# A hybrid linear-attention and softmax-attention layer on 8 cores: the shift tile first in the shared projections, and the inverse root of the second norm applied after the up products

**Profile.** One profiled execution on the slowest core, in us unless ns is written; L12 is line 12 of the kernel. 1 busy time (PEld: TensorE's weight loads), 2 busy tenths in 40 slices (PEclk: granted clock), 3 DMA queues, 4 the chain that ended last, 5 costly groups with the idle time before them and its releaser, 6 DMA issues. The chain is left out here.

```text
span 964.6 us, 15508 instructions; the slowest of 8 cores (935.8 to 964.6 us)
## 1 busy us (share of the span) xinstructions
PE 807.0 (84%) x5052; PEld 713.6 (74%) x5052; DVE 466.6 (48%) x822; ACT 394.1 (41%) x669; POOL 218.5 (23%) x201
## 2 busy tenths in 40 slices
PE   3648989999999868787885699995689999998995
PEld 1347888888888767566773477773678999998995
DVE  1063357876666464142445556643435454543442
ACT  1265565434532343350211367783426434433331
POOL 0023354443432000110132058884000000000000
PEclk9999999888888775687895679998787999999997
DMA  8971378555453322734244900000522544443441
GB/s 245 333 252 54 100 213 216 158 155 157 119 127 89 94 88 56 232 119 157 98 170 143 298 1 1 1 1 0 165 103 88 173 154 159 171 148 108 163 151 50
DMA packets 49341, 128.07 MB, mean 133 GB/s; under 512 B 6512, under 2 KB 32112, under 8 KB 40816
## 3 DMA queue, kind: packets, MB, share of 16 engines
q1 hardware_dynamic: 48032, 126.84, 42.5%
q10 hardware_dynamic: 1232, 0.24, 0.2%
HBM read 117.11 MB, written 9.96 MB: 132 GB/s over the span
## 5 line engine op out<-in xcount | busy, mean ns | idle before, releaser
L224 DVE TENSOR_TENSOR w_lo<-stage,w_hi 128x2048 fp32r<-128x2048 f32 (+1 forms) x44 | 90.0, 2050 | 70.7 <-ACT w_hi L218 70.7
L218 ACT ACTIVATE w_hi<-stage 128x2048 fp32r<-128x2048 f32 (+1 forms) x44 | 75.5, 1720 | 110.2 <-PE f_p L84 110.2
L82 PE MATMUL f_p<-f_h_hi,w_hi 128*128 128x288 f32 x352 | 105.9, 301 | 3.8 <-DVE f_h_lo L1946 3.4
L83 PE MATMUL f_p<-f_h_lo,w_hi 128*128 128x288 f32 x352 | 105.5, 300 | 0.0
L84 PE MATMUL f_p<-f_h_hi,w_lo 128*128 128x288 f32 x352 | 105.4, 299 | 0.0
L1612 POOL TENSOR_TENSOR t_tlo<-t_prob,t_thi 128x1024 fp32r<-128x1024 f32 (+1 forms) x38 | 87.3, 2312 | 54.7 <-ACT t_thi L1645 54.7
L82 PEld LDWEIGHTS f_p<-f_h_hi,w_hi 128*128 128x128 f32 x352 | 67.6, 192 | 5.8 <-issue 5.8
L1978 POOL TENSOR_TENSOR f_rs<-f_ms,neg_half 128x1 f32<-128x1 f32 (+1 forms) x6 | 3.2, 548 | 287.9 <-DVE f_ms L1923 287.9
L83 PEld LDWEIGHTS f_p<-f_h_lo,w_hi 128*128 128x128 f32 x352 | 67.8, 193 | 0.0
L84 PEld LDWEIGHTS f_p<-f_h_hi,w_lo 128*128 128x128 f32 x352 | 67.7, 192 | 0.0
L1660 DVE TENSOR_REDUCE t_mx<-t_pm 128x1 f32<-128x512 f32 x64 | 42.9, 688 | 36.8 <-PE t_pm L1727 35.8
(11 more groups left out here) (375 smaller groups left out, 2223.0 us busy)
## 6 DMA issues: line engine op xcount, KB each, us to landing
stage<-up_units SPq DMA_DIRECT2D x22, 1024.0 KB, 4.9
stage<-ada_units SPq DMA_DIRECT2D x13, 1024.0 KB, 6.1
stage<-down_units SPq DMA_DIRECT2D x16, 704.0 KB, 4.1
a_xs<-x_rows SPq DMA_DIRECT2D x18, 512.0 KB, 4.9
a_x<-x_tiles SPq DMA_DIRECT2D x18, 512.0 KB, 4.8
a_xm<-x_rows SPq DMA_DIRECT2D x14, 512.0 KB, 6.2
first_units<-ada_units SPq DMA_DIRECT2D x6, 1024.0 KB, 23.7
stage<-in_units SPq DMA_DIRECT2D x5, 1024.0 KB, 10.9
```

The source lines that it names most:

```text
L82: pe.matmul(out, ah, bh, start=first, stop=False, skip_group_check=skip)
L83: pe.matmul(out, ah, bl, start=False, stop=False, skip_group_check=skip)
L218: act.activation(ring_at(g, u, g.w_hi), staged(g, u), ACT.Copy).then_inc(g.s.w_hi, 1)
L224: dve.tensor_tensor(ring_at(g, u, g.w_lo), staged(g, u), ring_at(g, u, g.w_hi).bitcast(F32), ALU.subtract).then_inc(g.s.w_lo, 1)
```

**Starting point.**

| | value |
|---|---|
| median of 3 runs | 965.42 us (963.89 to 965.73) |
| the profiled execution | 966.36 us, span of its slowest core 964.6 us |
| spans of the 8 cores | 935.8 to 964.6 us, granted clock 0.909 to 0.870 |
| busy in the slowest core | TensorE 807.0 us (84%), VectorE 466.6, ScalarE 394.1, GpSimd 218.5 |
| 0 to 25, 25 to 50 us | DMA share 0.87 and 1.01, 246 and 335 GB/s, TensorE busy 7.7 and 15.2 us |
| 50 to 75 us | TensorE busy 13.2 of 25 us; 75 to 150: 68.8 of 75 |
| 150 to 300 us | TensorE busy 140.1 of 150 us at a granted clock of 0.81 to 0.87 |
| 650 to 675, 675 to 700 us | TensorE busy 13.5 and 17.4 us, granted clock 0.85 and 0.74 |
| 700 to 725, 725 to 750 us | TensorE busy 18.7 and 24.5 us, granted clock 0.81 and 0.79 |
| 800 to 850 us | TensorE busy 50.0 us, 380 products, granted clock 1.00; VectorE 24.9, ScalarE 21.3 |

**Task.**

```python
def rms_norm(x, g):
    return x * rsqrt(mean(x * x, axis=-1) + EPS) * g

def modulate(h, shift, scale):
    return h * (1.0 + scale) + shift

def block(x, cond, ...):
    sh1, sc1, g1, sh2, sc2, g2 = adaln_params(cond, ada_w, ada_b)   # silu(cond) @ ada_w + ada_b
    h = modulate(rms_norm(x, n1), sh1, sc1)
    out, k, v, s_f, s_b = mixer(h, ...)          # GLA heads and attention heads, then @ w_out
    x = x + g1 * out
    h = modulate(rms_norm(x, n2), sh2, sc2)
    x = x + g2 * ((silu(h @ w1) * (h @ w3)) @ w2)
    return x, k, v, s_f, s_b
# D_MODEL 1024, D_FF 2816, 2048 latent tokens (modulated by c), 256 context tokens (by c_ctx)
# y = rms_norm(x, final_g); keys, values and states are outputs too; all in float32
```

**Modification.** Shared projections: the shift tile is first in the order of tiles. The modulation's units 0 to 3 (the shift) are loaded first, then the first key and value unit and the low-rank unit, then units 4 to 7 with the gate keys' unit between them; the shift tile is projected while the last modulation units come in. The own and context tiles' shift and scale move from ScalarE (8 activations a tile) to VectorE (8 tensor_scalar a tile). Attention: in the last latent unit VectorE makes both parts of the first four tiles of the mixer's output and of the first output unit, which has buffers of its own. Feed-forward: the up products take x1 times the factor, without the inverse root, and two more columns, which hold the shift of latent and context rows; VectorE multiplies the products by the inverse root, and the shift's products are added as a bias, in silu's activation and in the gating. Row sums, root and its spreading run beside the first up unit. At the end one power serves all three row groups, GpSimd makes two of the eight output tiles, and the output goes out by two queues.

```diff
+HEAD_UNITS = [("ada", 0), ("ada", 1), ("ada", 2), ("ada", 3), ("in", 0), ("lr", 0), ("ada", 4), ("ada", 5), ("in", 1), ("ada", 6), ("ada", 7)]
+HEAD_SLOTS = (0, 1, 2, 3, 0, 1, 4, 5, 2, 6, 7, 5, 6)
...
-    order = [("ada", n) for n in range(ADA_FIRST)]
-    order += [("in", 0), ("lr", 0), ("in", 1), ("in", 2), ("in", 3)]
+    order = HEAD_UNITS + [("in", 2), ("in", 3)]
...
 def ring_at(g, u, part):
+    if u == LATE_UNITS[0]:
+        return g.first_out[part is g.w_lo][:, :]
...
-SEQ = [0, 1, N_LAT, N_LAT + 1, None] + list(range(N_OWN, N_LAT))
+SEQ = [None, 0, 1, N_LAT, N_LAT + 1] + list(range(N_OWN, N_LAT))
 NQ = len(SEQ)
-BIAS_AT = SEQ.index(None)
+BIAS_AT = 0
+N_KEPT = N_OWN + N_CTX
...
-                load_xs(0)
-                load_x(0)
-                for n in range(ADA_FIRST):
+                for n, u in enumerate(HEAD_UNITS):
                     load_unit(sp, g, n)
-                load_xs(1)
-                load_x(1)
-                for n in range(ADA_FIRST, ADA_FIRST + SHARED + 2):
+                    if u == ("in", 1):
+                        load_xs(1)
+                        load_x(1)
+                for n in range(len(HEAD_UNITS), ADA_FIRST + SHARED):
+                    load_unit(sp, g, n)
+                load_xs(2)
+                load_x(2)
+                load_xs(3)
+                for n in range(ADA_FIRST + SHARED, ADA_FIRST + SHARED + 2):
                     load_unit(sp, g, n)
...
+                def high_of(q):
+                    slot = x[:, q % X_SLOTS]
+                    if is_kept(q):
+                        act.wait_ge(s.w_lo, 3)
+                        act.wait_ge(s.h, nth(q))
+                    else:
+                        act.wait_ge(s.xn, nth(q))
+                    need(act, s.proj_b, q - 1)
+                    need(act, s.proj_v, min(q - 2, N_KEPT))
+                    act.activation(high(q), slot, ACT.Copy).then_inc(s.h_hi, 1)
+
+                for n in range(4):
+                    ada_out(n)
+                weights_high(0)
+                weights_high(1)
+                ada_out(4)
+                act.wait_ge(s.xb, 1)
+                act.activation(high(BIAS_AT), x[:, BIAS_AT], ACT.Copy).then_inc(s.h_hi, 1)
+                ada_out(5)
+                weights_high(2)
+                square(1)
+                act.wait_ge(s.proj_a, 1)
+                act.activation(bias[:, 0:W_A], p_a[:, 0:W_A], ACT.Copy).then_inc(s.kv_out, 1)
+                spread_out(1)
+                ada_out(6)
+                ada_out(7)
+                high_of(1)
+                square(2)
+                act.wait_ge(s.proj_b, 1)
+                act.activation(bias[:, W_A:W_AB], p_b[:, 0:GK], ACT.Copy).then_inc(s.kg_out, 1)
...
-                    if (q := at(1, anyone)) is not None:
-
-                        slot = x[:, q % X_SLOTS]
-                        if is_kept(q):
-                            c = int(SEQ[q] >= N_LAT)
-                            act.wait_ge(s.factor, 1)
-                            act.wait_ge(s.xn, q + 1)
-                            for k in range(KC):
-                                last = act.activation(slot[:, k, :], slot[:, k, :], ACT.Identity, bias=shift_of(g, 0, c, k), scale=factor_of(g, 0, c, k))
-                            last.then_inc(s.h, 1)
-                            act.wait_ge(s.h, q + 1)
-                        elif is_outside(q):
-                            act.wait_ge(s.xn, nth(q))
-                        else:
-                            act.wait_ge(s.xb, 1)
-                        need(act, s.proj_b, q - 1)
-                        need(act, s.proj_v, min(q - 1, BIAS_AT))
-                        act.activation(high(q), slot, ACT.Copy).then_inc(s.h_hi, 1)
+                    if (q := at(1)) is not None and q > 1:
...
+                ada_bias(dve, g, 0, 4)
+                dve.wait_ge(s.mod, 4)
+                dve.tensor_copy(x[:, BIAS_AT], bc(g.mod[:, 0:KC, 0], 2, P)).then_inc(s.xb, 1)
+                weights_low(0)
+                weights_low(1)
+                dve.wait_ge(s.h_hi, 1)
+                dve.tensor_tensor(lower(BIAS_AT), x[:, BIAS_AT], high(BIAS_AT).bitcast(F32), ALU.subtract).then_inc(s.h_lo, 1)
+                weights_low(2)
+                mean_square(1)
+                diagonal(1)
+                ada_bias(dve, g, 4, 4)
+                dve.wait_ge(s.mod, ADA_FIRST)
+                modulation(dve, g, 0, g.n_gain[:, 0, :])
+
...
+                def modulated(q):
+                    c, slot = int(SEQ[q] >= N_LAT), x[:, q % X_SLOTS]
+                    dve.wait_ge(s.factor, 1)
+                    dve.wait_ge(s.xn, nth(q))
+                    for k in range(KC):
+                        last = dve.tensor_scalar(slot[:, k, :], slot[:, k, :], factor_of(g, 0, c, k), shift_of(g, 0, c, k), ALU.mult, ALU.add)
+                    last.then_inc(s.h, 1)
+
+                def low_of(q):
+                    dve.wait_ge(s.h_hi, q + 1)
+                    dve.tensor_tensor(lower(q), x[:, q % X_SLOTS], high(q).bitcast(F32), ALU.subtract).then_inc(s.h_lo, 1)
+
+                modulated(1)
+                low_of(1)
+                mean_square(2)
+                diagonal(2)
...
                 for n in range(ADA_FIRST + 1):
                     if n < ADA_FIRST:
                         need(pe, s.ada_out, n - 1)
                         ada_product(pe, g, n, ada_bank(n))
+                    if n == 5:
+                        pe.wait_ge(s.mod, 4)
                     if n > 0:
                         ada_fold(pe, g, n - 1)
+                    if n == 5:
+                        pe.wait_ge(s.h_lo, 1)
+                        pe.wait_ge(s.w_lo, 2)
+                        project(BIAS_AT, p_a[:, 0:W_A], s.proj_a, columns_of(0, W_A))
+                        spread(1)
+                pe.wait_ge(s.w_lo, 3)
+                pe.wait_ge(s.ada_out, ADA_FIRST)
+                project(BIAS_AT, p_b[:, 0:GK], s.proj_b, columns_of(W_A, W_AB))
+                spread(2)
...
+                def ahead_of_output(j):
+
+                    rows, (hi, lo), u = g.mixT[:, 0:GH, :], (a[:, 0:GH, :] for a in g.mix_parts), LATE_UNITS[0]
+                    if j == 1:
+                        dve.tensor_copy(hi, rows).then_inc(s.mix_hi0, 1)
+                    if j == 2:
+                        dve.wait_ge(s.mix_hi0, 1)
+                        dve.tensor_tensor(lo, rows, hi.bitcast(F32), ALU.subtract)
+                    if j == 3:
+                        unit_arrived(dve, g, u)
+                        dve.tensor_copy(ring_at(g, u, g.w_hi), staged(g, u)).then_inc(s.w_hi, 1)
+                    if j == 4:
+                        ring_low(dve, g, u)
+
                 def part(v, j, n):
+                    if v == LAT_UNITS - 1:
+                        ahead_of_output(j - 2)
...
         y = x2
+        up_bank = lambda i, j: bank[4 * (i % 2) + j]
...
+                for k in range(GH, KC):
+                    act.activation(mix_hi[:, k, :], g.mixT[:, k, :], ACT.Copy).then_inc(s.mix_hi, 1)
...
+                def scaled(ct):
+
+                    act.wait_ge(s.x1, ct + 1)
+                    for c, r0, r1 in SEGMENTS:
+                        last = act.activation(h[:, ct, r0:r1], x1[:, ct, r0:r1], ACT.Copy, scale=factor_of(g, 1, c, ct))
+                    last.then_inc(s.h2, 1)
+                    act.wait_ge(s.h2, ct + 1)
+                    act.activation(h_hi[:, ct, 0:ROWS], h[:, ct, :], ACT.Copy).then_inc(s.h2_hi, 1)
...
+                act.wait_ge(s.factor, 2)
+                act.activation(h_hi[:, :, ROWS:WIDE], shifts(g, 1), ACT.Copy).then_inc(s.shift_hi, 1)
+                for n in range(1, 4 + 2):
...
-                act.wait_ge(s.factor, 2)
-                for k in range(KC + 1):
-                    if k < KC:
-                        act.wait_ge(s.xn2, k + 1)
-                        for c, r0, r1 in SEGMENTS:
-                            last = act.activation(h[:, k, r0:r1], h[:, k, r0:r1], ACT.Identity, bias=shift_of(g, 1, c, k), scale=factor_of(g, 1, c, k))
-                        last.then_inc(s.h2, 1)
-                    if k >= 1:
-                        act.wait_ge(s.h2, k)
-                        act.activation(h_hi[:, k - 1, :], h[:, k - 1, :], ACT.Copy).then_inc(s.h2_hi, 1)
+                            scaled(ct)
+                        for ct in (2 * n - 4, 2 * n - 3):
+                            square(x1, ct, s.x1)
+                def rstd_out(n):
+                    act.wait_ge(s.spread_rs, n + 1)
+                    need(act, s.gate_rows, n * NF)
+                    act.activation(rstd[:, :], spread_rs, ACT.Copy).then_inc(s.rstd, 1)
...
                 for j in range(NF + 2):
                     if 1 <= j < NF:
                         ring_high(act, g, ("up", j))
+                    if j == 1:
+                        rstd_out(0)
                     if 0 <= j - 1 < NF:
                         i = j - 1
```

(142 more changed lines are left out.)

231 lines of the change are left out of this document (116 added, 115 removed).

**Estimate beforehand.** TensorE, busy 84% of the span, was taken to set the end; its idle time and slow clock could be won. 14 + 8 + 13 + 1.5 - 2 = about 34 us off 965.4 gave 931; predicted 932 us, range 921 to 946.

**Effect.** Run time went down by 2.9%.

The changed kernel took 944.77 us (median of 4; 936.86 to 1002.73) beside 964.65 us before: ratio 0.9712, 95% interval 0.967 to 0.9753. Beside 11 executions of the kernel before on another occasion it took 944.94 us (median of 7) against 962.45: ratio 0.9861, interval 0.9801 to 0.9921. The medians differ by 20 and 17.5 us. A ratio is taken over the fast executions alone, which in the first comparison are two of the changed kernel's four (936.86 and 938.59 us), and a median over all of them. The profiled execution took 938.59 us, its slowest core 936.7.

The account below looks back on a forecast made before the run.

Parts of the forecast that it names:

- The head: Shared projections: first own tile ready near 54 us (8.5 us), shift tile's products fill TensorE's wait (2.9 and 3.2); 14 us.
- The handoff from attention: Attention to feed-forward: first unit split before the barrier, TensorE starts near 674.3 us instead of 682.6; 8 us.
- The root after the up products: Feed-forward's start: waits of 3.0 and 3.4 us, slow-paced steps (about 3) and low clock (5) go, 1.5 stay; 13 us.
- The end: Kernel's end: two of three powers go, two of eight outputs leave VectorE, against a copy of the root; 1.5 us.
- The rival: Up units: VectorE's 4.5 instead of 3.2 us of work delays low parts, 2 us in each of 22; 975 us; slower 0.03.

**Why the direction and the range were right, and three terms of the sum too large.**

The main cause of the measured time is feed-forward with its handoff from attention: alone, with the shared part as before, it took the fastest core of an execution from 937.0 to 921.3 us. The new head alone took it to 935.0. Both together gave 919.5, and 944.8 us in the slowest core. The forecast was 932 us, 34 less than before, in a range of 921 to 946. On cores whose clock wasn't lowered the change gained 17.5 us, half of that; that the measured median still lies inside the range, near its upper end, owes to the range's width and is luck: the largest term of the sum was not there.

**The head: the step that failed.** The prediction counted 14 us: about 8.5 for the first own tile, ready near 54 us instead of starting at 62.5, and 6 for the shift tile's products, less something. The tile was ready at 54.06 us, and the shift tile's products did go into the wait. But TensorE started the own tile at 62.74, and the second own tile at 78.8, where it was 78.0 before (median over the cores). Two things were missed. The first is TensorE's order: it takes its work as the program has it, and the diagonals of the next tiles, whose rows came later, stood in front. The row of the kernel before had shown it: its wait of 10.78 us ended with a diagonal (a_diag), 1.5 us after the first own tile's low part was ready (61.0 us). The second is VectorE. Up to the second tile's low part it has the splits of the value weights (4.5 us), the gates' weights (6.5) and, new, that tile's shift and scale (2.0, and 1.3 of waiting for the high part behind it); the next tile's shift and scale, beside a GpSimd operation, then takes 4.78. With TensorE's first own products moved ahead of the diagonal, and the gates' weights moved behind the second tile, the first tile began at 57.5 us and the second still at 80.8 (80.2 without these moves, same core), as TensorE then waited for the gates' weights; TensorE's order alone was not run. With only shift and scale put back on ScalarE the second own tile started at 76.3 us and the fastest core took 913.7 us, 4.2 to 5.8 less, the smaller figure against the changed kernel of the same occasion. So the shift tile in front is worth some 7.6 us (921.3 to 913.7), and VectorE's shift and scale takes 4 to 6 of it back. The prediction had written that VectorE's splits might "take some back", and put no number to it.

**The handoff from attention.** 8 us were forecast, as the first output unit is split before the barrier. From the last product of attention to the first output product it is 3.7 us (660.1 to 663.84) where it was 12.0 (670.6 to 682.60): 8.3. What was not in the sum is the price: VectorE's four large operations ran beside GpSimd's low parts of the probabilities, whose longest went from 2.42 to 4.42 us; TensorE waited 3.7 us for them where it had waited 0.5, its granted clock fell to 0.52 after the longest wait, and attention took 131.2 us instead of 125.0. With the split moved back behind the barrier the longest was 2.43 us and attention took 126.1, while the fastest core took 4.7 us more. The net of the step is 2 to 5 us, not 8. The Trainium skill, SBUF — State Buffer, Who interferes with whom, says that copies and casts of VectorE in its two-port modes, and its operations with two SBUF inputs, contend with a GpSimd instruction that reads SBUF for a pair of ports, and that in a two-port mode one blocks the other for a whole instruction. The trace agrees that they hold each other up, by the lengths 2.42 and 4.42 us.

**The root after the up products.** 13 us were forecast for waits and a slow start that go, and 2 against them, for two more columns in the up products and a longer turn to the down products: 11. From the first output product to the first down product it is 181.8 us where it was 192.3, 10.5 less. That term came as forecast. 11.5 us go ahead of the first up product (42.1 to 30.6), 1.0 comes back behind it (150.2 to 151.2), where the row sums and the root's spreading now stand as well; 0.6 of this 1.0 is TensorE's wait at the turn, 5.2 us where it was 4.6. The two waits for diagonal and low part are gone, and the first up products follow at the higher clock, 2.4 GHz, where they had begun at the lower, 1.2 GHz, after TensorE had idled 3.0 and 3.4 us. TensorE in the 10 us in which the up products begin, before (slowest core) and changed:

```profile
720.00:730.00 10.00, 6.31 (x19) 0.50 0.01 2
```

```profile
690.00:700.00 10.00, 10.00 (x82) 1.00 0.29 107
```

**The end.** The forecast 1.5 us were not there: from the first down product to the end it is 0.7 us more. The one power for all rows takes 0.85 us where three took 1.57, but a copy of the root (0.41) is new, and VectorE needs 3.73 us for six output tiles while GpSimd makes its two, where eight took 3.49 before. The timeline of the changed kernel's last 12 us, and two rows of the kernel before:

```profile
925.19 0.85 POOL L2129 TENSOR_TENSOR f_rs<-f_ms,neg_half 128x3 f32<-128x3 f32 x1 [223.07 <-DVE f_ms L2063]
...
928.83 0.41 ACT L2012 ACTIVATE f_rstd<-f_p 128x288 f32<-128x288 f32 x1 [4.19 <-PE f_p L2148]
929.34 3.73 DVE L2122 SCALAR_TENSOR_TENSOR f_x<-f_x,n_gain,f_rstd 128x288 f32<-128x288 f32 x6 [2.57 <-ACT f_rstd L2012]
929.44 2.03 POOL L2133 TENSOR_TENSOR f_x<-f_h,f_rstd 128x288 f32<-128x288 f32 x2 [3.40 <-ACT f_rstd L2012]
```

```profile
953.47 1.57 POOL L1978 TENSOR_TENSOR f_rs<-f_ms,neg_half 128x1 f32<-128x1 f32 x3 [234.39 <-DVE f_ms L1923]
...
957.84 3.49 DVE L1971 SCALAR_TENSOR_TENSOR f_x<-f_x,n_gain,f_p 128x288 f32<-128x288 f32 x8 [2.08 <-PE f_p L1994]
```

**The rival.** The forecast's strongest way to end slower was that VectorE, with more work in each up unit, makes the low parts of the weights late (975 us). It did not come: TensorE was busy 50.0 of 50 us from 750 to 800 us, with VectorE at 32.5.

**The clock.** 34 us were summed and 28 lie between the two profiled spans, which looks close and is not: 15 of the 28 are the granted clock of 0.81 on four cores of the kernel before from about 170 to 310 us, and the change's own part is 14 (by the stages) to 17.5 (by the fastest core). The low clock also came with the new head alone (two of eight cores), with feed-forward alone (two of eight) and in a second profiled execution of the changed kernel (two of eight).

**What to carry to other kernels.**

A tile that is ready earlier helps only if every engine's fixed order lets it and its successor pass: follow the second tile as well as the first, and add up the engine that the work is moved to over the stretch up to there (here VectorE, from 62 to 77 us with one pause of 1.3). Work put into VectorE's idle time beside GpSimd's elementwise operations is to be priced with both operations prolonged (here GpSimd's 2.42 us to 4.42). On eight cores compare each stage over all cores, and the undisturbed cores with each other, before a difference of the slowest core is put down to the change.

**What the runs showed of the hardware.**

A third level of the granted clock, beside 1.2 and 2.4 GHz: 0.81 of full speed, held from about 170 to 310 us in the kernel before. It came on pairs of cores (0 and 1, 4 and 5; in another execution 6 and 7, or 2 and 3) while the other pair of the same die was at 0.97 to 1.00, and cost 15.4 us of the 344 up to the last projection product. The Trainium skill, TensorE: Matmul & The Clock Gate, Seeing it yourself, tells of a peak-current limit that takes a whole die to 13/16 of the clock when three of its cores run dense matmuls. The level agrees (13/16 is 0.8125, the rows show 0.81); that it takes the whole die does not agree with cores 0 and 2 of the kernel before, 0.81 and 1.00 from 200 to 300 us, and here the rows decide.

Operations of VectorE and GpSimd prolong each other also when they are small: a cast of 100x512 took 2.63 us beside a GpSimd multiplication of 128x1024 that began 0.5 us earlier, and 0.42 us where GpSimd was idle. The multiplication took 2.86 us there and 2.36 where VectorE was idle. Eight shift-and-scale operations took 4.78 us beside such a multiplication, which took 2.37, and 1.96 where GpSimd was idle.
